# Two layers of a hybrid diffusion backbone: both attention branches run by pairs of heads, with the two score products in the row halves of the PE array, the two P·V products in its column halves, and one copy out of PSUM for each pair

### What does this kernel compute?

```python
SEQ, CTX_LEN, HEAD_DIM, DEPTH = 512, 256, 64, 2
...
def neighbourhood_attention(q, k, v, k_ctx, v_ctx, rpb):
...
    s_loc = jnp.einsum('brnqhd,brinjhd->bhrnqij', qg, kg).astype(jnp.float32) * scale + bias[None]
    s_loc = jnp.where(col_ok[:, :, None, :], s_loc, -jnp.inf)
    s_loc = s_loc.reshape(B, H, rows, ncb, NA_QC, kh * NA_KC)
    s_ctx = jnp.einsum('brnqhd,bmhd->bhrnqm', qg, k_ctx).astype(jnp.float32) * scale
    p = jax.nn.softmax(jnp.concatenate([s_loc, s_ctx], axis=-1), axis=-1).astype(v.dtype)
    p_loc = p[..., :kh * NA_KC].reshape(B, H, rows, ncb, NA_QC, kh, NA_KC)
    p_ctx = p[..., kh * NA_KC:]
    o = jnp.einsum('bhrnqij,brinjhd->brnqhd', p_loc, vg) + jnp.einsum('bhrnqm,bmhd->brnqhd', p_ctx, v_ctx)
    return o.reshape(B, S, H * d)

def window_attention(q, k, v, k_ctx, v_ctx, sink):
...
    ok = (kpos[:, None, :] >= 0) & (kpos[:, None, :] < S) & (jnp.abs(qpos[:, :, None] - kpos[:, None, :]) <= SWA_WINDOW)
    s_loc = jnp.einsum('bnqgrd,bnkgd->bgrnqk', qb, kwin).astype(jnp.float32) * scale
    s_loc = jnp.where(ok, s_loc, -jnp.inf)
    s_ctx = jnp.einsum('bnqgrd,bmgd->bgrnqm', qb, k_ctx).astype(jnp.float32) * scale
    s_sink = jnp.broadcast_to(sink.astype(jnp.float32).reshape(G, rep)[None, :, :, None, None, None], s_loc.shape[:-1] + (1,))
    p = jax.nn.softmax(jnp.concatenate([s_loc, s_ctx, s_sink], axis=-1), axis=-1).astype(v.dtype)
```

### What does the change do?

Scores: in NA the two heads of a pair are issued together in every second step, as lat, lat, ctx, ctx, the two heads taking rows 0 to 63 and 64 to 127 of the array in turn; the scores of four units have space in PSUM, one bank each. In SWA the scores of each unit are issued as before. P·V: every second step, for both heads of a pair, in turn by blocks of 128 keys, with 64 columns of values each; one head's product goes to partitions 0 to 63 of the PSUM bank, the other's to 64 to 127. ACT copies the pair out at once. The copied transposes have four buffers in place of two, and so v_st and q_2nd lie elsewhere. Two further edits come with it: the two masks of an SWA unit are added by one DVE instruction where there are two, and the SWA values are copied once, not twice side by side.

```diff
@@ -146,10 +146,10 @@
         k_st = view(21760, TOK)
         q_st = view(22528, TOK)
         prob = view(23296, 2, 640)
-        probT = view(24576, 2, 5 * P)
-        v_st = view(25856, 10, P)
-        vw_st = view(5376, NT, P)
-        q_2nd = view(26112, TOK)
+        probT = view(24576, 4, 5 * P)
+        v_st = H[:].rearrange("p a b -> p (a b)")[:, 3072:3072 + 10 * P].rearrange("p (a b) -> p a b", b=P)
+        vw_st = view(5376, NT, HD)
+        q_2nd = view(6176, TOK)
         rpbT = H[:].rearrange("p a b -> p (a b)")[:, 0:8 * ROWS * TW].rearrange(
             "p (h r w) -> p h r w", h=8, r=ROWS)
 
@@ -322,6 +322,14 @@
                 return lambda ap: ap[:, n * P:(n + 1) * P]
             return lambda ap: ap[:, 0:SEQ].rearrange("p (r c) -> p r c", c=GRID_W)[:, :, n * QC:(n + 1) * QC]
 
+        def score_span(kind, u, s0):
+
+            if kind == NA:
+                at = 512 * (u % 4) - 256
+            else:
+                at = 1024 * (u % 2)
+            return at + s0, at + 512, at + 768
+
         def flow(l, kind):
 
 
@@ -573,46 +581,60 @@
                         pe.wait_ge(a_sk, g * 3 + 3 * (2 * l + 1))
                     ub = p * UN[l] + unit_base(l, kind)
 
+                    def score(u, part):
+
+                        pp, (what, hh, n, s0) = todo[u]
+                        ks, qs = k_st[hh * HD:(hh + 1) * HD], (q_st, q_2nd)[pp][hh * HD:(hh + 1) * HD]
+                        lo, mid, hi = score_span(kind, u, s0)
+                        lhs = qs[:, (SEQ if what == "ctx" else 0) + n * P:(SEQ if what == "ctx" else 0) + (n + 1) * P]
+                        if part == 1:
+                            pe.matmul(PSF[:, mid:hi], lhs, ks[:, SEQ:TOK], start=True, stop=True).then_inc(a_s, 1)
+                        elif what == "lat":
+                            if kind == NA:
+                                rhs = ks[:, 0:SEQ].rearrange("p (r c) -> p r c", c=GRID_W)[
+                                    :, :, key_start(n):key_start(n) + KC]
+                            else:
+                                rhs = ks[:, max(n - 1, 0) * P:min(n + 2, LT) * P]
+                            pe.matmul(PSF[:, lo:mid], lhs, rhs, start=True, stop=True)
+
                     for u in range(U + 3):
-                        if u < U:
-                            pp, (what, hh, n, s0) = todo[u]
-                            ks, qs = k_st[hh * HD:(hh + 1) * HD], (q_st, q_2nd)[pp][hh * HD:(hh + 1) * HD]
-                            at = 1024 * (u % 2)
-                            lhs = qs[:, (SEQ if what == "ctx" else 0) + n * P:(SEQ if what == "ctx" else 0) + (n + 1) * P]
+                        if u < U and kind == SWA:
                             if u >= 2:
                                 pe.wait_ge(a_p, ub + (u - 1))
-                            if what == "lat":
-                                if kind == NA:
-                                    rhs = ks[:, 0:SEQ].rearrange("p (r c) -> p r c", c=GRID_W)[
-                                        :, :, key_start(n):key_start(n) + KC]
-                                else:
-                                    rhs = ks[:, max(n - 1, 0) * P:min(n + 2, LT) * P]
-                                pe.matmul(PSF[:, at + s0:at + 512], lhs, rhs, start=True, stop=True)
-                            pe.matmul(PSF[:, at + 512:at + 768], lhs, ks[:, SEQ:TOK], start=True, stop=True).then_inc(a_s, 1)
+                            score(u, 0)
+                            score(u, 1)
+                        elif u < U and u % 2 == 0:
+                            if u >= 4:
+                                pe.wait_ge(a_p, ub + (u - 2))
+                            for part in range(2):
+                                for x in range(2):
+                                    score(u + x, part)
                         if u == 1 and kind == NA and ZN[l] == 4:
 
                             pe.wait_ge(s_wqk, p * 16 + 16 * ((PAIRS + 1) * l + 2))
                             pe.wait_ge(a_oc, ub)
                             z(wqk, p, 3, 7)
-                        w = u - 3
-                        if 0 <= w < U:
-                            if w == 1 and kind == NA and ZN[l] == 4:
+                        d = (u - 4) // 2
+                        if u % 2 == 0 and d >= 0:
+                            if d == 1 and kind == NA and ZN[l] == 4:
                                 pe.wait_ge(a_zc, p * ZN[l] + (z_base(l) + 4))
-                            pp, (what, hh, n, s0) = todo[w]
+                            pp, (what, hh, n, s0) = todo[2 * d]
                             blocks = (768 - s0) // P
-                            pe.wait_ge(a_pt, ub + (w + 1))
-                            pe.wait_ge(a_oc, ub + (w - 1))
-                            if w == 0:
+                            pe.wait_ge(a_pt, ub + (2 * d + 2))
+                            pe.wait_ge(a_oc, ub + (2 * d - 2))
+                            if d == 0:
                                 pe.wait_ge(a_v, (g if kind == SWA else p) + (6 * l + 4 * kind + 1))
                             for b in range(5 - blocks, 5):
-                                if kind == NA:
-                                    v = v_st[:, (8 + b - 3) if b >= 3 else 2 * n + (b - 1), :]
-                                else:
-                                    v = vw_st[:, LT + b - 3 if b >= 3 else max(n - 1, 0) + b - (5 - blocks), :]
-
-                                mm = pe.matmul(PS[:, 6 + w % 2, 0:P], v, probT[:, w % 2, b * P:(b + 1) * P],
-                                               start=b == 5 - blocks, stop=b == 4)
-                            mm.then_inc(a_o, 1)
+                                for hh in range(2):
+                                    if kind == NA:
+                                        v = v_st[:, (8 + b - 3) if b >= 3 else 2 * n + (b - 1), hh * HD:(hh + 1) * HD]
+                                    else:
+                                        v = vw_st[:, LT + b - 3 if b >= 3 else max(n - 1, 0) + b - (5 - blocks), :]
+
+                                    mm = pe.matmul(PS[hh * HD:(hh + 1) * HD, 6 + d % 2, 0:P], v, probT[:, (2 * d + hh) % 4, b * P:(b + 1) * P],
+                                                   start=b == 5 - blocks, stop=b == 4)
+                                    if b == 4:
+                                        mm.then_inc(a_o, 1)
                         w = u - 2
                         if 0 <= w < U:
                             blocks = (768 - todo[w][1][3]) // P
@@ -833,31 +855,30 @@
                             act.activation(q[:, 0:nq], qwT[:, p + pp, 0:nq], ACT.Copy).then_inc(a_sk, 1)
                     ub = p * UN[l] + unit_base(l, kind)
                     for u in range(U + 3 + more):
-                        w = u - 3
-                        if 0 <= w < U:
-                            pp, (what, hh, n, s0) = todo[w]
-                            half = slice(hh * HD, (hh + 1) * HD)
-                            act.wait_ge(a_o, ub + (w + 1))
-                            src = PS[half, 6 + w % 2, 0:P]
-                            dst = q_tokens(kind, what, n)(oT[1 + kind][half, p + pp, :])
+                        d = (u - 4) // 2
+                        if u % 2 == 0 and 0 <= d < U // 2:
+                            pp, (what, hh, n, s0) = todo[2 * d]
+                            act.wait_ge(a_o, ub + (2 * d + 2))
+                            src = PS[:, 6 + d % 2, 0:P]
+                            dst = q_tokens(kind, what, n)(oT[1 + kind][:, p + pp, :])
                             if what == "lat" and kind == NA:
                                 src = src.rearrange("p (r c) -> p r c", c=QC)
-                            act.activation(dst, src, ACT.Copy).then_inc(a_oc, 1)
+                            act.activation(dst, src, ACT.Copy).then_inc(a_oc, 2)
                         w = u - 2
                         if 0 <= w < U:
                             lo = todo[w][1][3] - P
                             act.wait_ge(a_t, ub + (w + 1))
-                            if w >= 2:
-                                act.wait_ge(a_o, ub + (w - 1))
-                            act.activation(probT[:, w % 2, lo:640], PSF[:, 2048 + lo:2048 + 640], ACT.Copy).then_inc(a_pt, 1)
+                            if w >= 4:
+                                act.wait_ge(a_o, ub + (w - 3))
+                            act.activation(probT[:, w % 4, lo:640], PSF[:, 2048 + lo:2048 + 640], ACT.Copy).then_inc(a_pt, 1)
                         if u < U:
                             pp, (what, hh, n, s0) = todo[u]
                             c = att[:, u % 8, :]
-                            at = 1024 * (u % 2)
+                            lo, _, hi = score_span(kind, u, s0)
                             act.wait_ge(a_nm, ub + (u + 1))
                             if u >= 2:
                                 act.wait_ge(a_t, ub + (u - 1))
```

(30 more changed lines are left out.)

### What does the profiler show before the change?

The page is one execution under the profiler, slowest core; times in us unless marked ns, Lnnn a source line. Parts: engine busy times, 40 slices in busy tenths (PEclk is TensorE's granted clock), DMA queues, the critical chain, the costliest instruction groups (busy, mean ns, idle before and its releaser), DMA issues.

```text
span 5209.5 us, 41073 instructions
## 1 busy us (share of the span) xinstructions
PE 4422.2 (85%) x12169; PEld 2127.5 (41%) x12169; DVE 3314.9 (64%) x8035; ACT 1238.3 (24%) x3238; POOL 1482.7 (28%) x1365
## 2 busy tenths in 40 slices
PE   7999999978888888878787779899978887888877
PEld 3566555433333333333333335564433333333332
DVE  3346464367777777777777852451147777777776
ACT  1246100022222222222222212340012222222221
POOL 0000011024444444444444410000014444444443
PEclk9999999989999999999999989899989999999999
DMA  4110344269999999999999961102139999999998
GB/s 188 59 40 1 122 163 157 75 252 421 417 413 414 417 411 420 420 411 415 414 412 419 416 257 50 46 18 89 55 143 421 421 419 414 412 418 420 412 415 355
DMA packets 221563, 1516.55 MB, mean 291 GB/s; under 512 B 26026, under 2 KB 26794, under 8 KB 51906
## 3 DMA queue, kind: packets, MB, share of 16 engines
q0 software_dynamic: 195872, 1384.26, 64.8%
q1 hardware_dynamic: 25332, 130.09, 6.7%
q10 hardware_dynamic: 176, 0.08, 0.0%
HBM read 1509.01 MB, written 5.32 MB: 291 GB/s over the span
## 4 chain that ended last, share of the span: by engine, by line
PE 47%; DMA 30%; DVE 16%; ACT 4%; issue 3%; SPq 0%; POOL 0%; DVEq 0%; ACTq 0%; POOLq 0%
DMA arena<-in_peer_uv,expert_u 30%; PE PS L737 15%; PE PS L676 8%; DVE arena L1260 7%; PE PS L681 4%; PE PS L548 4%; PE PS L613 3%; PE PS L695 3%; PE PS L565 2%; PE PS L590 2%; PE PS L709 2%; PE PS L622 1%; PE PS L656 1%; ACT arena L945 1%; PE PS L591 1%
## 5 line engine op out<-in xcount | busy, mean ns | idle before, releaser
L737 PE MATMUL PS<-arena 128*128 128x512 f32 x5120 | 2434.2, 622 | 620.9 <-ACT arena L945 619.2
L1338 POOL DMA_INDIRECT arena<-in_peer_uv,expert_u x1280 | 1439.6, 1125 | 2801.8 <-PE PS L737 1739.4
L1260 DVE CUSTOM_DVE_ANT_0 arena<-arena,H 128x1024 f32<-128x1024 f32 x1280 | 1545.5, 1224 | 436.3 <-DMA arena<-in_peer_uv,expert_u 424.0
L737 PEld LDWEIGHTS PS<-arena 128*128 128x128 f32 x5120 | 963.2, 196 | 2013.4 <-issue 1155.0
L940 ACT ACTIVATE arena<-arena 128x2 f32<-128x2 f32 x640 | 130.3, 204 | 2128.7 <-DVE arena L1260 2128.6
L945 ACT ACTIVATE arena<-ident,arena 128x128 f32<-128x128 f32 x1280 | 443.9, 394 | 147.1 <-DVE arena L1263 145.5
L709 PE MATMUL PS<-arena 128*128 128x512 f32 (+1 forms) x768 | 310.1, 521 | 1.4 <-ACT arena L786 1.4
L1329 POOL DMA_DIRECT2D modb<-in_ada_t x76 | 40.1, 528 | 824.7 <-DVEq L81 824.7
L1263 DVE TENSOR_TENSOR arena<-arena 128x2 f32<-128x2 f32 x640 | 103.8, 162 | 233.8 <-ACT arena L940 233.8
L709 PEld LDWEIGHTS PS<-arena 128*128 128x128 f32 x768 | 145.6, 190 | 177.7 <-issue 175.1
L676 PE MATMUL PS<-arena,H 128*128 128x512 f32 (+1 forms) x576 | 213.7, 528 | 1.9 <-ACT arena L890 1.9
(11 more groups left out here) (148 smaller groups left out, 3911.3 us busy)
## 6 DMA issues: line engine op xcount, KB each, us to landing
modb<-in_ada_t POOLq DMA_DIRECT2D x80, 512.0 KB, 4.3
arena<-in_peer_uv,expert_u POOLq DMA_INDIRECT x1280, 13.0
H<-in_wgb SPq DMA_DIRECT2D x8, 2304.0 KB, 8.9
arena<-in_wgb SPq DMA_DIRECT2D x8, 2304.0 KB, 8.5
arena<-in_wqs SPq DMA_DIRECT2D x32, 576.0 KB, 8.3
arena<-in_w_tok SPq DMA_DIRECT2D x4, 2048.0 KB, 13.4
arena<-in_wqk SPq DMA_DIRECT2D x8, 1024.0 KB, 4.9
arena<-in_w_out SPq DMA_DIRECT2D x8, 1024.0 KB, 6.2
```

What stands on the lines that cost most here:

```text
L737: mm = pe.matmul(PS[:, 2 * e + half, :], diag[:, c % DIAGS, :], UV[:, c % RING, D + half * 512:D + (half + 1) * 512], start=x == 0, stop=x ...
L1260: dve.tensor_tensor_reduce(row, row, H[:, k, :], 1.0, 0.0, ALU.mult, ALU.add, act_in[:, e, s:s + 1]).then_inc(u_dot, 1)
L1338: pool.indirect_dma_start(UV[:, c % RING, :], None, t["peer_uv"][l], bass.IndirectOffsetOnAxis(ap=expert_u[:, n % AHEAD, s:s + 1], axis=0) ...
```

### How long did it take before?

| | |
|---|---|
| median of 3 runs | 5214.31 us (5213.69 to 5216.15) |
| the profiled execution | 5211.28 us, its span 5209.5 us |
| PE busy | 4422.2 us, 85% |
| DVE busy | 3314.9 us, 64% |
| ACT busy | 1238.3 us, 24% |
| granted PE clock, mean of the span | 0.959 |
| PE, 198 to 488 us: L613 (P·V) / L565 (projection) / L591 / L622 (transposes) / L590, busy | 88.0 / 69.2 / 53.1 / 47.8 / 44.0 us |

### Did it help?

The kernel now needs 0.85% less time.

| | before | after |
|---|---|---|
| median | 5215.23 us (4 runs, 5213.69 to 5220.70) | 5170.19 us (4 runs, 5169.34 to 5177.34) |
| ratio, 95% interval | | 0.9915 (0.9903 to 0.9927) |
| profiled execution, span | 5209.5 us | 5168.0 us |
| PE busy | 4422.2 us | 4333.9 us |
| DVE / ACT busy | 3314.9 / 1238.3 us | 3305.1 / 1220.5 us |

The change is 0.85% faster, 45 us. In the rows of the changed kernel L598 and L591 are the score matmuls, L634 is P·V, L644 the transposes, L1090, L1099 (masks of SWA) and L1124 (maximum) are DVE's, L866, L873 and L881 ACT's copy out, copy of the transposes and exponential.

The account below looks back on a forecast made before the run. PE was taken to set the pace in the attentions, DVE close behind. Gains of 9, 19, 6 and 4 us sum to 38, less 5 for bursts: 33 us, 0.6%, so 5181 us, range 5156 to 5207 us.

Parts of the forecast that it names:

- PE's share of an NA unit falls to 1.6 us and DVE's 2.40 us bounds it: NA latent units: with two heads running at once PE needs about 1.6 us a unit, so DVE's 2.40 us chain bounds it.
- The latent NA units, counted as 9 us: Attentions, 64 latent NA units: 0.18 us of DVE idle time saved in each, 11 us, of which 9 counted.
- Context units, counted as 19 us: Context units, where PE is the limit: 0.8 us for each of 16 in NA, 0.4 for 16 in SWA, 19 us.
- The SWA masks, counted as 6 us: Middle SWA units: one mask instruction of about 0.43 us replaces two taking 0.63, 0.20 x 32 units, 6 us.
- DVE alone holds the SWA latent units: SWA: a full unit is held by DVE, with no idle time before its two masks; basis of the 6 us mask gain.
- The projection phases and the copy of values, counted as 4 us: P·V inside the projection phases and the single copy of values may give 4 us.
- The 5 us taken off for bursts: Attentions: P·V of two units delays the transposes behind it and ACT waits for the pair; 5 us deducted.
- The way to the other side: Latent units: less busy PE granted clock 0.50, 1.6 us become 3.2, time ends near 5230 us; slower given chance 0.06.

### Why was the prediction right, and which of its terms were mis-sized?

**The main cause.** The kernel got faster because the two heads of a pair use the two halves of the PE array at the same time, in the attentions, where PE set the pace. The profile shows it as durations: P·V of two units takes 1.02 us of PE, where one unit's took 0.88 us, and the scores of two NA units take 1.07 us, where one unit's took 1.06.

For P·V, two runs of the changed kernel show that this is what the gain needs. In the first only the order was altered, head after head instead of in turn by blocks, with the half-width weights, the four buffers and the single copy out kept. A pair's P·V then took 1.51 us and the kernel 5199.76 us, 30 us above the changed kernel's 5170.19. In the second P·V was also at full width, 128 columns of weights (with that come two copies out of PSUM for a pair and the SWA values copied twice), so that nothing of it could overlap: 5234.37 us, 64 us above the changed kernel and 0.3% slower than the kernel before. The clock is not what cost them this: their attentions had about 115 and 108 us at the low clock, the changed kernel's about 120. Nor are narrow weights quicker by themselves: within one head the matmuls of P·V start 0.109 us apart at half width, and 0.88 / 8 = 0.11 us at full width.

What the scores give is less sharp. With NA scores one unit a step the time was 5200.99 us, but a body at the full clock was as short as with pairs (45.45 and 45.42 us), and the loss lay in longer stretches at half the clock, about 180 against 120 us of the attentions. Why the clock stayed low for longer there is open.

This agrees with what the Trainium skill's page TensorEngine Tiling (Array Packing) states under Theoretical Speedup, up to twice the rate for two tiles of 64: the scores reach it (2.0), P·V 1.7 (1.76 / 1.02).

**The step that PE's share of an NA unit falls to 1.6 us and DVE's 2.40 us bounds it** held in mechanism. PE's share is (1.07 + 1.02 + 2 x 0.65) / 2 = 1.7 us. DVE's chain is 2.31 us, with no idle time in it. DVE is not far ahead of the next limit: without the addition of the NA column mask, 0.46 us of its chain, a pair of units fell only from 4.62 to 4.18 us, and DVE waited 0.41 us in it for scores, as the round through PE and ACT comes next. The NA stages fell by 8.5 us in that run; the total fell by only 1 us, as the first layer's SWA stage rose by 7.7 with a longer low clock.

**How the gain divides.** DVE takes one maximum of each unit's scores. The intervals between successive maxima divide the 42.3 us by which the attentions fell. The forecast was a sum of 9 us for latent NA units, 19 for context units, 6 for the SWA masks and 4 for the projection phases and the copy of values, less 5 for bursts.

**The latent NA units, counted as 9 us, gave 13.5.** The forecast multiplied the 0.18 us of DVE's idle time in one unit by 64. In the first layer the seven intervals of a body shrank by 1.0 and 0.8 us together in the two bodies at the full clock, and by 0.2 to 0.3 us in the two bodies where a stretch at half the clock now fell: 2.2 us in four bodies. In the second they shrank by 2.5 to 3.2 us a body, about 11 us in four: there two of them fell in a stretch at half the clock before (3.49 and 4.01 us), where PE's work weighs twice as much; after, they were 2.31 and 3.30.

**Context units, counted as 19 us, gave 16.7**: four NA ones went from 7.74 to 5.30 us, 0.61 each where 0.8 was taken, and SWA ones shrank by 0.43 each where 0.4 was.

**The SWA masks, counted as 6 us**, held in mechanism: 2.69 us between maxima become 2.49, and this is 32 x 0.20 us. Putting two instructions back cost 10 us in all, the other 4 with a longer low clock. But the step behind this term, that DVE alone holds the SWA latent units, failed for the second layer. There DVE waited for scores in the kernel before:

```profile
3402.04 0.30 DVE L1077 TENSOR_TENSOR PS<-PS,swa_mask 128x128 f32<-128x128 f32 x1 [0.55 <-PE PS L591]
...
3404.83 0.63 DVE L1077 TENSOR_TENSOR PS<-PS,swa_mask 128x128 f32<-128x128 f32 x2 [0.54 <-PE PS L591]
```

At the full clock the last seven intervals of each SWA body there fell from 19.92 to 17.21 us, and the masks are 0.8 us of that. The eight intervals ahead of them, where the low clock lies, rose by 3.6 and 3.0 us. So all SWA latent units together, masks included, gave only 3.1 us.

**The projection phases and the copy of values, counted as 4 us.** The stretches between bodies and at the ends of stages gave 9.0. No run tells how this divides between P·V in them and the copy.

**The 5 us taken off for bursts** do not show in the changed kernel at the full clock. The fear itself was sound: at full width, with P·V of two units in one step, DVE waited 0.98 us for the scores behind it and the kernel was slower than before.

So the sum, 33 us, was 9 too small for the attentions, and 12 for the medians. That it came no further off is in part luck: three terms were 15 us too cautious together, and two were 5 us too high.

**The way to the other side was real, and took part of the gain.** The forecast said that a less busy PE may be granted half the clock. The attentions had about 120 us at that level after the change and 80 before. In the first SWA body of the second layer three successive intervals between maxima were 5.60, 3.12 and 4.65 us at the low clock; the same three took 3.03, 2.46 and 2.91 us before. With six extra matmuls in stretches of each SWA body where PE idles, the clock at the start of the first layer's SWA bodies was 1.00 where it had been 0.50, the mean clock of the second layer's SWA stage rose from 0.78 to 0.91, and the kernel took 5148.75 us. So the low clock in the SWA bodies costs the changed kernel some 21 us, about half of what the change gives. It did not undo the change, as the unit's PE work had been cut as well.

**What the parts add up to.** Putting P·V back to full width costs 64 us, undoing the pairing of NA scores 31, the merged mask 10: far more than 45. They are not shares. The schedule by pairs puts P·V of two units into one step, and pays for it unless they overlap; and P·V's part alone on the kernel before gave only 14.5 us, with about 180 us at the low clock in the attentions.

### What carries over to other kernels?

Where two heads of 64 are multiplied one after the other, put them into the two halves of the array and alternate their instructions: here it made P·V of a pair 1.7 times and the scores 2 times as quick, and a queue of pairs without that overlap was a loss. Then read which engine's chain is next (DVE, 2.31 us a unit here) and how far the one behind it is (0.2 us), before counting on more. After any cut of PE's work, compare the granted clock of the stage, not of the whole span, and try a few throwaway matmuls that fit into PE's idle stretches: 6 in each of four bodies gave 21 us, while 14, which did not fit into them, gave no gain (5179.75 us).

### What did the runs show of the hardware that was not expected?

Matmuls in different halves of the array overtook each other. With the scores issued as head 0 local, head 0 context, head 1 local, head 1 context, both local ones still started first (263.10 us, the context ones at 263.64), and the four took 1.07 us as in the alternating order; two turns, local and context, took one unit 1.06 us before, and run strictly in order these four would need three (an estimate). The Trainium skill's page TensorE: Matmul & The Clock Gate, under Part 3: Packing small matmuls, states that matmuls keep the program's order in start and end; the measured starts and the 1.07 us do not fit that for row halves, and the measurement decides. In column halves the same reordering undid two thirds of the overlap (1.02 to 1.51 us, against 1.76 with none): head 1's first matmul of P·V started at 264.67 us, when five of head 0's eight had started.

The low clock does not cost the same in each execution. The kernel with the NA scores one unit a step took 5186.73 to 5212.61 us in ten executions, 5186.73 to 5195.94 in the three with a mean granted clock of 0.956 and 5203.97 to 5212.61 in the four with 0.949 or 0.950. The changed kernel lay within 8 us in four, at 0.955 to 0.958.
